# Eight projection jobs ordered by sequence, and a second weight buffer, at the front of an encoder layer

**Trace summary.** How to read it: one execution, slowest core, us unless ns; L and a number is a source line. 1 busy time by engine, 2 the same in 40 slices (tenths; PEclk the granted TensorE clock), 3 DMA queues, 4 the chain that set the end, 5 groups by cost and what they waited for, 6 DMA issues and landing times.

```text
span 1084.3 us, 14798 instructions
## 1 busy us (share of the span) xinstructions
PE 992.8 (92%) x4935; PEld 824.1 (76%) x4935; DVE 824.3 (76%) x1022; ACT 708.3 (65%) x931; POOL 346.8 (32%) x192
## 2 busy tenths in 40 slices
PE   3999999878999999943999999999999999999995
PEld 3789997756777788843888888888888888888874
DVE  5658789977789422254798889888898889888983
ACT  6367766467698311141798778877797778877772
POOL 0000062443366000032063356434653356413320
PEclk9999999989999999965999999999999999999998
DMA  7111101000300553376899999999999999999851
GB/s 252 45 44 45 44 13 40 1 0 1 118 1 20 200 191 117 118 298 225 310 373 391 379 393 410 376 383 394 387 401 386 393 389 392 385 387 372 316 165 29
DMA packets 75232, 248.95 MB, mean 230 GB/s; under 512 B 9356, under 2 KB 16568, under 8 KB 75192
## 3 DMA queue, kind: packets, MB, share of 16 engines
q1 hardware_dynamic: 70584, 231.64, 55.8%
q0 software_dynamic: 4608, 16.78, 6.1%
HBM read 231.63 MB, written 16.78 MB: 229 GB/s over the span
## 4 chain that ended last, share of the span: by engine, by line
PE 73%; DVE 13%; ACT 8%; issue 4%; DMA 1%; SPq 0%; POOL 0%; ACTq 0%; DVEq 0%; POOLq 0%
PE bank L904 22%; PE bank L906 21%; PE bank L905 21%; PE bank L910 5%; DVE e_lo L1423 2%; ACT e_hi L835 2%; PE bank L1064 1%; DVE swapped L1192 1%; PE bank L1027 1%; PE bank L1028 1%; DVE ib L1319 1%; DMA x_nat<-in_x_prompt_dram 1%; DVE row_stat L1349 1%; DVE probT_lo L1361 1%; ACT prob L795 1%
## 5 line engine op out<-in xcount | busy, mean ns | idle before, releaser
L904 PE MATMUL bank<-e_hi,xsT_hi 128*128 128x512 f32 x512 | 201.7, 394 | 1.6 <-DVE xsT_lo L1428 1.4
L905 PE MATMUL bank<-e_lo,xsT_hi 128*128 128x512 f32 x512 | 199.9, 390 | 0.0
L906 PE MATMUL bank<-e_hi,xsT_lo 128*128 128x512 f32 x512 | 199.8, 390 | 0.0
L612 POOL COPY idx_now<-idx_all 128x1 uint32 (+1 forms) x16 | 157.1, 9818 | 27.1 <-DMA y_dram<-ys,idx_now 27.1
L835 ACT ACTIVATE e_hi<-raw_gate 128x1024 fp32r<-128x1024 f32 x128 | 134.6, 1061 | 35.3 <-PE bank L906 33.7
L1423 DVE TENSOR_TENSOR e_lo<-raw_down,e_hi 128x1024 fp32r<-128x1024 f32 x128 | 146.9, 1218 | 2.3
L1423 DVE TENSOR_TENSOR e_lo<-raw_up,e_hi 128x1024 fp32r<-128x1024 f32 x128 | 146.7, 1217 | 1.4 <-ACT e_hi L835 1.3
L1423 DVE TENSOR_TENSOR e_lo<-raw_gate,e_hi 128x1024 fp32r<-128x1024 f32 x122 | 141.2, 1218 | 4.7 <-ACT e_hi L835 4.7
L835 ACT ACTIVATE e_hi<-raw_up 128x1024 fp32r<-128x1024 f32 x128 | 126.5, 1057 | 1.7 <-PE bank L906 0.3
L835 ACT ACTIVATE e_hi<-raw_down 128x1024 fp32r<-128x1024 f32 x128 | 125.2, 1058 | 1.1 <-PE bank L906 0.8
L904 PEld LDWEIGHTS bank<-e_hi,xsT_hi 128*128 128x128 f32 x512 | 96.5, 189 | 22.3 <-DVE xsT_lo L1428 1.8
(11 more groups left out here) (213 smaller groups left out, 2108.0 us busy)
## 6 DMA issues: line engine op xcount, KB each, us to landing
raw_gate<-in_exp_w_gate_dram SPq DMA_DIRECT2D x64, 1024.0 KB, 10.6
raw_up<-in_exp_w_up_dram SPq DMA_DIRECT2D x64, 1024.0 KB, 8.2
raw_down<-in_exp_w_down_dram SPq DMA_DIRECT2D x64, 1024.0 KB, 7.1
w_raw<-in_w_in_dram SPq DMA_DIRECT2D x7, 1024.0 KB, 5.3
wo_raw<-in_w_out_dram SPq DMA_DIRECT2D x8, 512.0 KB, 4.1
y_dram<-x SPq DMA_DIRECT2D x8, 512.0 KB, 5.1
h_rows<-h SPq DMA_DIRECT2D x8, 512.0 KB, 2.9
x_nat<-in_x_prompt_dram SPq DMA_DIRECT2D x4, 512.0 KB, 5.5
```

Source lines behind the costliest of these rows:

```text
L612: pool.tensor_copy(idx_now[:, 2:3], idx_all[:, bass.ds(e, 1)] if not isinstance(e, int) else idx_all[:, e:e + 1]).then_inc(idx_copied, 1)
L904: pe.matmul(out, l_hi, r_hi, start=first, stop=False)
L905: pe.matmul(out, l_hi, r_lo, start=False, stop=False)
L906: return pe.matmul(out, l_lo, r_hi, start=False, stop=last)
```

**Old kernel.**

- time, median of 3: 1085.77 us (1085.38 to 1087.96)
- the profiled execution: 1086.06 us, span 1084.3 us
- PE, PEld: 992.8 us (92%), 824.1 us (76%)
- DVE, ACT, POOL: 824.3 us (76%), 708.3 us (65%), 346.8 us (32%)
- mean granted clock: 0.97

**Computes.**

```python
def _encoder_layer(x, ...):
    h = _rmsnorm(x, norm1_g)
    proj = h @ w_in                                  # 1024 -> 1792
    q, k, v, xr, gate = split(proj)                  # 512, 128, 128, 512, 512
    attn_out = attention(rope(rmsnorm(q)), rope(rmsnorm(k)), v)
    xc = _centred_dwconv(xr, conv_w, conv_b)         # 4 taps
    h_lru = rglru(xc, forward) + rglru(xc, backward) # gated linear recurrences
    mixed = concat([attn_out, h_lru * gelu(gate)])
    x = x + mixed @ w_out
    return x + _expert_choice_moe(_rmsnorm(x, norm2_g), ...)   # 16 experts, SwiGLU
```

**Patch.** The first eight jobs run as groups 0 and 1 for the first sequence, then groups 0 and 1 for the second. Jobs 0, 1 and 4 are done in halves of 256 tokens, and jobs 2 and 3 in two parts of four inner steps, between which the blocks of the second sequence are turned. The first weight group is loaded ahead of block 2, in two halves; the second has a buffer of its own (w1_raw) and is loaded ahead of block 4. The steps of the recurrence stand two jobs later in the list (c = 5 + 4 ct in place of 3 + 4 ct); those of the preparation of q and k stay at the same n. The normalisation's one step is split into square_x, norm_x, turn_x, hi_x and lo_x, with the same instructions.

```diff
+    w1_raw = at("w1_raw", SM + 32 * K, [P, KC, GW], F32)
...
-    ORDER = [(g, j) for g in range(3) for j in range(JOBS)]
+    ORDER = [(g, 2 * half + j) for half in range(2) for g in range(2) for j in range(2)]
+    ORDER += [(2, j) for j in range(JOBS)]
...
-    steps = [("sum_squares", 0)]
-    for b in range(NB + 1):
-        steps.append(("normalise", b))
-        if b == BPS - 2:
-            steps.append(("w_hi", 0))
-        if b == BPS - 1:
-            steps += [("w_lo", 0), ("vectors",)]
-        if b in (BPS - 1, BPS + 1):
-            steps.append(("project", (b - BPS + 1) // 2))
+    HALF = S // 2
+    steps = [("square_x", 0), ("norm_x", 0), ("square_x", 1), ("norm_x", 1), ("turn_x", 0), ("turn_x", 1),
+             ("hi_x", 0), ("lo_x", 0), ("w_hi", 0, 0), ("w_lo", 0, 0), ("hi_x", 1), ("lo_x", 1), ("w_hi", 0, 1), ("w_lo", 0, 1),
+             ("project_half", 0, 0)]
+    for b in range(2, BPS):
+        steps += [("square_x", b), ("norm_x", b), ("turn_x", b)]
+        if b == 2:
+            steps.append(("project_half", 1, 0))
+    steps += [("hi_x", 2), ("lo_x", 2), ("vectors",), ("hi_x", 3), ("lo_x", 3), ("project_half", 0, 1), ("project_half", 1, 1),
+              ("w_hi", 1), ("w_lo", 1)]
+    for i, b in enumerate(range(BPS, NB)):
+        steps += [("square_x", b), ("norm_x", b), ("project_part", 2 + i // 2, i % 2), ("turn_x", b)]
+        if i:
+            steps += [("hi_x", b - 1), ("lo_x", b - 1)]
+        if i == 2:
+            steps += [("empty", 0), ("empty", 1)]
+    steps += [("project_half", 4, 0), ("hi_x", NB - 1), ("lo_x", NB - 1), ("project_half", 4, 1), ("empty", 2), ("empty", 3)]
     steps.append(("softplus",))
     LRU_AT = {}
     for ct in range(CT):
-        c = 3 + 4 * ct
+        c = 5 + 4 * ct
         for n, step in ((c + 1, ("gates", ct, 0)), (c + 2, ("gates", ct, 1)), (c + 3, ("decay", ct)),
                         (c + 3, ("conv", ct + 1)), (c + 4, ("scan", ct))):
...
-    LRU_AT.setdefault(3, []).append(("conv", 0))
+    LRU_AT.setdefault(5, []).append(("conv", 0))
...
         g, j = ORDER[n]
-        if n >= 2:
+        if n >= 5:
             steps.append(("project", n))
         first = [step for step in LRU_AT.get(n, []) if step[0] in ("scan",)]
         steps += first
-        if n:
+        if n >= 5:
             steps.append(("empty", n - 1))
-        for w in range(1, NG):
-            if n == max(FIRST_OF[w - 1], LAST_OF[w - 2] + 1 if w >= 2 else 0):
+        for w in range(2, NG):
+            if n == max(FIRST_OF[w - 1], LAST_OF[w - 2] + 1):
                 steps += [("w_hi", w), ("w_lo", w)]
         steps += [step for step in LRU_AT.pop(n, []) if step not in first]
...
+        def load_x(b):
             src = (x0 if b < BPS else x1)[0, (b % BPS) * P:(b % BPS + 1) * P, :]
             sp.dma_start(x_nat[:, b, :], src).then_inc(x_loaded[b], 16)
-            if b == 0:
-                sp.dma_start(g1b[:, :], norm1_g[0:1, :].to_broadcast([P, D])).then_inc(g1_loaded, 16)
-            if b == 1:
-                for at_row, rows_in in rows:
-                    sp.dma_start(vec_rows[at_row:at_row + rows_in.shape[0], :], rows_in).then_inc(vec_loaded, 16)
-            if b == BPS - 2:
-                load_w(0)
+
+        load_x(0)
+        sp.dma_start(g1b[:, :], norm1_g[0:1, :].to_broadcast([P, D])).then_inc(g1_loaded, 16)
+        load_x(1)
+        first = w_in[0, :, GROUPS[0][2]:GROUPS[0][2] + GW].rearrange("(k p) n -> p k n", p=P)
+        for part in range(2):
+            ks = slice(part * KC // 2, (part + 1) * KC // 2)
+            sp.dma_start(w_raw[:, ks, :], first[:, ks, :]).then_inc(w0_loaded[part], 16)
+        for b in range(2, BPS):
+            load_x(b)
+        sp.dma_start(w1_raw[:, :, :], w_in[0, :, GROUPS[1][2]:GROUPS[1][2] + GW].rearrange("(k p) n -> p k n", p=P)).then_inc(w1_loaded, 16)
+        for at_row, rows_in in rows:
+            sp.dma_start(vec_rows[at_row:at_row + rows_in.shape[0], :], rows_in).then_inc(vec_loaded, 16)
+        for b in range(BPS, NB):
+            load_x(b)
         sp.wait_ge(pool_ready, 5)
         load_bd(0)
...
-        for g in range(1, NG):
-            sp.wait_ge(wlo_done, g)
+        for g in range(2, NG):
+            if g == 2:
+                sp.wait_ge(w0_lo_done, 2)
+            else:
+                sp.wait_ge(wlo_done, g - 1)
             load_w(g)
             if 1 <= g - 1 < CT:
...
                 g, = arg
-                act.wait_ge(wraw_loaded, 16 * (g + 1))
+                if g == 1:
+                    act.wait_ge(w1_loaded, 16)
+                else:
+                    act.wait_ge(wraw_loaded, 16 * (g - 1))
                 if g >= 2:
                     act.wait_ge(proj_done, LAST_OF[g - 2] + 1)
-                act.activation(w_hi[:, g % 2, :, :], w_raw[:, :, :], ACT.Copy).then_inc(whi_done, 1)
+                act.activation(w_hi[:, g % 2, :, :], (w1_raw if g == 1 else w_raw)[:, :, :], ACT.Copy).then_inc(whi_done, 1)
             elif kind == "softplus":
                 act.wait_ge(sp_abs_done, 1)
...
                     ins.then_inc(xt_done, 1)
+            elif kind == "project_half":
+                n, half = arg
+                seq, j = divmod(ORDER[n][1], 2)
+                pe.wait_ge(ht_lo_done, BPS * (2 * seq + half + 1))
+                if n >= 4:
+                    pe.wait_ge(*evacuated(n - 4))
+                tok, ch = slice(half * HALF, (half + 1) * HALF), slice(j * P, (j + 1) * P)
+                for k in range(KC):
+                    if half == 0 and n == 0 and k % 4 == 0:
+                        pe.wait_ge(w0_lo_done, k // 4 + 1)
+                    src = slice(seq * S + half * HALF, seq * S + (half + 1) * HALF)
+                    ins = product(bank[:, n % 4, tok], w_hi[:, 0, k, ch], w_lo[:, 0, k, ch], hT_hi[:, k, src], hT_lo[:, k, src],
+                                  k == 0, k == KC - 1)
+                if half:
+                    ins.then_inc(proj_done, 1)
+            elif kind == "project_part":
+                n, part = arg
+                j = ORDER[n][1]
+                pe.wait_ge(wlo_done, 1)
+                ch = slice(j * P, (j + 1) * P)
+                for k in range(part * KC // 2, (part + 1) * KC // 2):
+                    ins = product(bank[:, n, :], w_hi[:, 1, k, ch], w_lo[:, 1, k, ch], hT_hi[:, k, 0:S], hT_lo[:, k, 0:S],
+                                  k == 0, k == KC - 1)
+                if part:
+                    ins.then_inc(proj_done, 1)
             elif kind == "vectors":
                 pe.wait_ge(vec_loaded, 5 * 16)
-                pe.transpose(bank[:, 0, 0:44], vec_rows[:, :], ident[0:44, 0:44]).then_inc(vec_t, 1)
+                pe.transpose(bank[:, 3, 0:44], vec_rows[:, :], ident[0:44, 0:44]).then_inc(vec_t, 1)
                 pe.wait_ge(vec_copied, 1)
             elif kind == "project":
                 n, = arg
                 g, j = ORDER[n]
...
                 what, c0, _ = GROUPS[g]
-                if g == 0 and j % 2 == 0:
-                    pe.wait_ge(ht_lo_done, BPS * (j + 2))
-                if n == FIRST_OF[g]:
-                    pe.wait_ge(wlo_done, g + 1)
+                if g > 1 and n == FIRST_OF[g]:
+                    pe.wait_ge(wlo_done, g)
...
                 dve.wait_ge(tabs_done, 13)
+                dve.wait_ge(bd_lo_done, CT)
                 dve.wait_ge(qkv_out, qkv_ready(b))
...
                 w = [vecs[:, V_CONVW + CT * i + ct:V_CONVW + CT * i + ct + 1] for i in range(TAPS)]
-                dve.wait_ge(xr_out, JOBS * (ct // 2) + 3 + ct % 2)
+                dve.wait_ge(xr_out, ORDER.index((ct // 2, 2 + ct % 2)) + 1)
                 link(dve.tensor_scalar(xcs, taps[0], w[0], vecs[:, V_CONVB + ct:V_CONVB + ct + 1], ALU.mult, ALU.add))
```

More of the change, by code:

```diff
@@ L213, in layer_program @@
     xn_ready, xt_done, ht_hi_done, ht_lo_done = sem("xn_ready"), sem("xt_done"), sem("ht_hi_done"), sem("ht_lo_done")
+    w0_loaded = [sem("w0_loaded0"), sem("w0_loaded1")]
+    w0_hi_done, w0_lo_done = sem("w0_hi_done"), sem("w0_lo_done")
+    w1_loaded = sem("w1_loaded")
     wraw_loaded, whi_done, wlo_done = sem("wraw_loaded"), sem("whi_done"), sem("wlo_done")
@@ L425, in load_w @@
             sp.dma_start(w_raw[:, :, :], w_in[0, :, col:col + GW].rearrange("(k p) n -> p k n", p=P)).then_inc(wraw_loaded, 16)
-        for b in range(NB):
+        def load_x(b):
             src = (x0 if b < BPS else x1)[0, (b % BPS) * P:(b % BPS + 1) * P, :]
             sp.dma_start(x_nat[:, b, :], src).then_inc(x_loaded[b], 16)
-            if b == 0:
-                sp.dma_start(g1b[:, :], norm1_g[0:1, :].to_broadcast([P, D])).then_inc(g1_loaded, 16)
-            if b == 1:
-                for at_row, rows_in in rows:
-                    sp.dma_start(vec_rows[at_row:at_row + rows_in.shape[0], :], rows_in).then_inc(vec_loaded, 16)
-            if b == BPS - 2:
-                load_w(0)
+        load_x(0)
[12 more added lines that the diff above has]
+            load_x(b)
         sp.wait_ge(pool_ready, 5)
```

(53 more changed lines are left out.)

**Estimate beforehand.** It took the front as bound by normalising, turning and splitting the input, and VectorE as without slack up to attention. 1085.8 + 5 (later recurrence) + 11.6 (late scan) = 1102; it predicted 1101 us, range 1092 to 1109.

**Outcome.** Change in run time: +2.1%.

The changed kernel takes 1109.75 us (median of four, 1106.33 to 1110.73) against 1085.76 us (1085.38 to 1087.96): slower by a ratio of 1.0211, 95% interval 1.0196 to 1.0226. By this ratio, which compares means, the loss is some 23 us; the two medians lie 24.0 us apart. The profiled execution's span is 1107.0 us, at a mean granted clock of 0.958, where it was 1084.3 us at 0.970. The busy times of the engines hardly moved: DVE 824.3 us in both, PE 997.9 us for 992.8, and so the 22.7 us are, for VectorE, waits.

What follows compares the result with a forecast made beforehand.

Steps and rivals of the forecast that it cites:

- TensorE's lead at the front is not on the path: At the front, TensorE comes out about 6 us ahead, but this lead does not set the end.
- The recurrence two jobs later, 11.1 us less the lead of 6: 5 us: In the recurrence, standing two jobs later in the list: each step starts about 5 us later.
- The turns wait for the rotary tables, and the scan of 11.6 us is pushed behind them: After the fourth conv, VectorE idles for the tables and does the third scan step afterwards: 11.6 us paid in full.
- VectorE has no slack up to attention: Up to attention near 225 us, VectorE is 98% busy, so the late scan's 11.6 us are paid in full.
- The later phases move as a block: The later phases have the same work and shift together, adding no term of their own to the 16.6 us.
- the first term: In the recurrence, two jobs later: plus 11.1 us, minus TensorE's lead of 6, so about 5 us.
- The second: After the fourth conv, the third scan step done behind the turns that wait for the tables: 11.6 us.

**Why the prediction was right in its direction and too low in its size.**

The main cause of the loss, worth 14 of the 24 us between the medians: the recurrence was moved two jobs down the common list and the preparation of q and k was not, so that the first four squares, sums and turns of that preparation came to stand ahead of the fourth tile's sigmoids in ScalarE's list, and two of the four turns ahead of the third scan step in VectorE's. With these four squares, sums, turns and rotations alone put behind that tile's gates, the changed kernel takes 1095.7 us in place of 1109.75; TensorE's wait of 18.3 us for these sigmoids, and VectorE's wait of 7.5 us for the root behind them (the square root for the norm of q and k), are gone. The 10 us that are left go with the recurrence itself, whose fourth conv ends 10.2 us later.

- **That the kernel gets slower, and that TensorE's lead at the front is not on the path.** Right. The lead was put at about 6 us. With recurrence and preparation both two jobs later, the kernel takes 1102.2 us with the old front and 1095.5 us with the new one, so it measured 6.7 us; it reaches the end only by bringing the recurrence forward. The old front with only the recurrence moved takes 1115.0 us, more than the changed kernel: the front is a gain that the rest of the change gives away.
- **The recurrence two jobs later, 11.1 us less the lead of 6: 5 us.** The mechanism holds, the size was too small: the fourth conv ends at 145.9 in place of 135.8 us, 10.2 us later. The lead was sized well and the two jobs were not: with the old front and only the recurrence moved, the fourth conv ends at 153.0 us, 17.2 us late for the forecast 11.1, of which the new front gives 7.1 back. The sum left out whom the recurrence meets at its new places. In the changed kernel the first conv ended only 2.5 us late (58.16 and 55.66 us), the second 8.4 us (87.52 and 79.16 us): at job 8 VectorE now waits 6.07 us for rounded weights and works 2.3 us on their split ahead of the decay's products. With the preparation two jobs later too, and the splits of jobs 8 and 12 put behind the conv, the fourth conv came 2.8 us earlier and the time fell from 1095.5 to 1093.2 us, a difference at the edge of what is measured; what makes up the other part of this term was not tried apart.
- **The turns wait for the rotary tables, and the scan of 11.6 us is pushed behind them.** The scan was pushed back, by 11.5 us relative to the conv, and the stretch from the fourth conv to attention did grow, by 11.7 us; but the price was not that of the pushed scan, and here the prediction failed. It took the 18.5 us from conv to tables as fixed. They were ready 9.7 us after the conv (145.93 to 155.58 us), and VectorE waited for them for 3.9 us. With the scan put back in front of the turns the kernel took 1105.4 us, only 4 us less and not 11.6. The prediction followed VectorE's list alone; the rest of the loss went through ScalarE's. There, squares that wait for VectorE's sums stand ahead of the fourth tile's sigmoids. TensorE idles for 18.3 us for want of the PSUM banks that these free, its granted clock is 0.50 from 170 to 180 us, its next matmuls start 0.43 us apart where they are 0.23 at full clock, and the root is 7.5 us late. The pushed scan has a part in this: one of these sigmoids writes ib, a buffer that the third scan step still reads, and so waits for its end at 174.4 us as well. But with the scan in front of the turns, where it ended at 161.2 us, the squares still held that sigmoid until 176.2 us and TensorE idled for 15.3 us. With both out of the way, 14 us came back; taking away the squares and leaving the scan pushed back was not tried.
- **VectorE has no slack up to attention.** It held for the kernel before (4.9 us idle from the fourth conv to attention) and did not for the changed one, whose VectorE idles for 17.3 us there. A saturated engine stays so only if what feeds it keeps its order.
- **The later phases move as a block.** Right: 21.9 us late at the start of attention, 22.7 at the end.

The forecast of 1101 us was 8 to 9 us too low. The measured time lies at the upper edge of the range that was given (1109 us): the median is 0.75 us above it, and the ratio of 1.0211 on 1085.76 us gives 1108.7 us. Some 5 us of the error are the first term, 10.2 for 5, and 1.4 us are that the terms add up to 1102.4 us and not to 1101. The second came out near its forecast (the span grew by 22.7 - 10.2 = 12.5 us after the fourth conv, for 11.6), but that is luck, since restoring the order it blamed brought back only 4 us.

**What to carry to other kernels.**

When one family of steps is moved in a list that all engines share, go through the list of every engine, not only of the busiest one, and look for a step that waits on another engine and now stands ahead of one which a third engine needs; here squares of 0.7 us, waiting for VectorE's sums, stood ahead of sigmoids for which TensorE waited 18 us. Steps that keep each other's time (here recurrence and preparation) should be moved together, and a lead at the front is worth something only as far as the steps that set the end come earlier by it. Whether the new front would pay with the later tiles of the recurrence back at their old places was not tried; the best kernel tried here, at 1093.2 us, is still slower than the one before. The time from a producer's start to its end, taken from a trace, holds only as long as its neighbours stay: ask what ran beside it.

**What the runs showed of the hardware.**

GpSimd's work on the rotary tables took 13.1 us while VectorE scanned beside it, and 5.1 us where VectorE mostly waited. The timelines of POOL, first before, then after:

```profile
141.16 6.82 POOL L546 COPY gains<-gains 128x16 f32<-128x16 f32 x8 [139.31 <-DMA gains<-in_k_norm_g_dram]
148.07 5.51 POOL L551 TENSOR_TENSOR tab<-cos_sin,gains 128x256 f32<-128x256 f32 x4
```

```profile
150.44 1.53 POOL L570 COPY gains<-gains 128x16 f32<-128x16 f32 x8 [148.59 <-DMA gains<-in_k_norm_g_dram]
152.05 2.81 POOL L575 TENSOR_TENSOR tab<-cos_sin,gains 128x256 f32<-128x256 f32 x4
```

Eight small copies (gains) took 6.82 us in one place and 1.53 in the other. In the changed kernel with the turns put behind the scan, so that the scan runs beside them again, they took 7.33 us. The Trainium skill, SBUF — State Buffer, section Who interferes with whom, says that a VectorE instruction with two inputs in SBUF contends with a GpSimd instruction that reads SBUF; the trace agrees, as the operations beside the slow copies (mult from mult and rt, ib from ib and mult) have two such inputs. The fast copies had one such operation beside them (xc_lo, until 150.97 us), and then none.

TensorE's granted clock was 1.00 from 160 to 165 us in the changed kernel and 0.50 from 170 to 180 us, in a wait from 163.5 to 181.8 us; it was back at 0.97 in the stretch from 185 to 190 us. Each row has start:end, length, the busy time of PE, PEld, DVE, ACT and POOL, the granted clock, the DMA share and GB/s:

```profile
160.00:165.00 5.00, 3.46 (x29) 3.25 (x28) 4.89 (x7) 1.06 (x1) 3.35 (x4) 1.00 0.01 3
...
170.00:180.00 10.00, 0.00 (x0) 0.00 (x0) 9.72 (x16) 4.79 (x5) 1.86 (x2) 0.50 0.00 0
...
185.00:190.00 5.00, 5.00 (x23) 4.08 (x22) 0.00 (x0) 3.53 (x4) 0.00 (x0) 0.97 0.46 161
```

The Trainium skill, TensorE: Matmul & The Clock Gate, section What's actually happening, gives 1.2 GHz for an idle array and 2.4 GHz for a warm one; the 0.43 and 0.23 us between the starts of 512-column matmuls agree with these two levels. By these starts I estimate the clock's own share in that place as small: eight matmuls at 0.20 us more each, 1.6 us, against the 18.3 us of the wait.
